# Retention values with frames on the partitions, two Strassen pairs in the in-projection, six blocks per retention head, two plain blocks ahead of HGRN

### What does this kernel compute?

```python
h = _rms_norm(x, g_pre_mix)
z = h @ w_in                                  # (1152, 1024) @ (1024, 10240)
q_a, k_a, v_a, g_a, q_b, f_b, i_b, g_b, m_a, m_b = _split_cols(z)   # ten parts of 1024

qa = _rope(q_a, pos); ka = _rope(k_a, pos) * RET_DK ** -0.5
o_a, s_ret_new = _retention(qa, ka, v_a, s_ret, chunk)              # per head
y_a = (silu(g_a) * _head_rms(o_a)) @ w_a

f = lb + (1 - lb) * sigmoid(f_b)
o_b, s_hg_new = _hgrn2(q_b, 1 - f, i_b, log(f), s_hg, block)
y_b = (silu(g_b) * _head_rms(o_b)) @ w_b

x = x + _rms_norm((sigmoid(m_a) * y_a + sigmoid(m_b) * y_b) @ w_out, g_post_mix)
u = square(relu(_rms_norm(x, g_pre_ffn) @ w_up))
x = x + _rms_norm(u @ w_down, g_post_ffn)
# retention, per chunk:  out = (q k^T * dmat) v + (q * xi) S ;  S = dec * S + (k * zeta)^T v
```

### Which lines change?

The 80 blocks of the in-projection are dealt out anew. The eight V blocks of retention become 18 tiles ahead of the heads, each of 128 frames by 512 columns, with the frames stationary and the weights moving; the result has frames on the partitions and goes to a scratch of its own, so that the V transposes and the copy of V out of PSUM are no longer in the head. Four more blocks (K and gate of head 0) are made as two Strassen pairs, with the functions that the up-projection uses, now called with a pair number. Two blocks come first (before: eight), each retention head runs under six blocks (18 slots) with its first tile in slot 7 (before: 8), two blocks without head work stand between the last retention head and HGRN, and HGRN has its five per head. The stores of states and the loads of the next retention head are reordered in SyncE's program. At the end of the up-projection SyncE issues the first loads of the down-projection ahead of the store of the second last pair.

```diff
-RET_SLOTS = 8 * NC
+RET_BLOCKS = 6
+RET_SLOTS = RET_BLOCKS * NC
-RA = 8
+RA = 7
-R_GATE = (8, 9, 14)
+R_GATE = (7, 8, 13)
+GAP = 2
+NZ = 3 - GAP // 2
+NP = NZ + NQ - NPL
+VT = 2 * NT
-        ZV = sb("ZV", [P, 2, T], F32, pr)
+        ZV = sb("ZV", [P, NT, RD], F32, pr)
-        NRB = 10 * KT
+        NRB = 2 + RET_BLOCKS * RH + GAP + HG_BLOCKS * HH
+        NHB = NRB - HG_BLOCKS * HH
 # SyncE
+            for s in range(NZ):
+                if s + 2 < NZ:
...
+                if s == NZ - 1:
+                    sp.wait_ge(uo_lo, op_base(s) + 7 - NZ % 2 * 7)
+                    load_w(2)
+                    load_w(3)
+                if s:
+                    z_pair_store(s - 1)
+            sp.wait_ge(up_mm, 14 * NZ - 2)
+            sp.wait_ge(uo_lo, op_base(NZ - 1) + 7)
+            sp.dma_start(CS[:, :, :], a["c_rope"]).then_inc(c_in, 16)
...
+            load_rq(0)
             for h in range(RH):
-                for j in range(8):
-                    n = 8 + 8 * h + j
+                for j in range(RET_BLOCKS):
+                    n = 2 + RET_BLOCKS * h + j
                     load_w(n + 2)
...
+                if h < RH - 1:
+                    z_stored(RET_BLOCKS * h + 7 - 2 * NZ)
+                    sp.wait_ge(R.o_full, 9 * h + 8)
+                    load_rq(h + 1)
+                else:
+                    z_stored(26 - 2 * NZ)
+                    ret_mixed(sp)
+                    load_q(0)
                 sp.wait_ge(R.st_ev, 16 * h + 9)
...
+                ret_store(h, 2)
+            for n in range(NHB - GAP, NHB):
+                load_w(n + 2)
+                store_z(n - 1)
...
-            ret_mixed(sp)
-            z_stored(38)
-            load_q(0)
...
-                if q > NPL:
+                if NPL < q < NQ - 1:
                     uq_store(q - 1)
...
             uq_load(0)
             wq_load(0, 1)
             uq_load(1)
-            sp.wait_ge(up_mm, 14 * (NQ - NPL))
+            uq_store(NQ - 2)
+            sp.wait_ge(up_mm, 14 * NP)
 # TensorE
-            with pe.Fori(1, 4) as m:
-                for p in range(2):
-                    for c in range(NC):
-                        gemm(2 * m + p, m, p, c)
+            def v_tile(i):
+
+                g, t = divmod(i, NT)
+                bank, ts = psum[VB[i % 3]], slice(t * P, (t + 1) * P)
...
+                for k in range(KT):
+                    v = 4 * g + k // 2
+                    hi, lo = VW[V_SLOT[v]]
+                    if t == 0 and k % 2 == 0:
+                        pe.wait_ge(wc_lo, v + 1)
+                    pe.matmul(bank[:, :], XH[:, k, ts], hi[:, k % 2, :], start=(k == 0), stop=False)
+                    pe.matmul(bank[:, :], XH[:, k, ts], lo[:, k % 2, :], start=False, stop=False)
+                    last = pe.matmul(bank[:, :], XL[:, k, ts], hi[:, k % 2, :], start=False, stop=(k == KT - 1))
...
+            for i in range(VT):
+                v_tile(i)
...
+            for s in range(NZ):
+                strassen(s)
+            pe.wait_ge(v_ev, VT)
+            pe.wait_ge(up_a, 8 * NZ)
+            pe.wait_ge(up_d, 6 * NZ)
...
                 for e in range(2):
-                    pe.transpose(PT[:, e * P:(e + 1) * P], ZV[:, e, s], ident[:, :])
-                for e in range(2):
-                    last = pe.transpose(PT[:, (2 + e) * P:(3 + e) * P], KR[:, e, s], ident[:, :])
+                    last = pe.transpose(PT[:, e * P:(e + 1) * P], KR[:, e, s], ident[:, :])
...
-                last = pe.matmul(PO[:, 0:RD], at[:, :], kv[:, 0, :], start=True, stop=(t == 0), skip_group_check=True)
+                last = pe.matmul(PO[:, 0:RD], at[:, :], zv, start=True, stop=(t == 0), skip_group_check=True)
...
-                    gemm(8 + 8 * h + j, 4 + 4 * h + j // 2, j % 2, c)
+                    gemm(2 + RET_BLOCKS * h + j, None, j % 2, c)
...
+            for n in range(NHB - GAP, NHB):
+                for c in range(NC):
+                    gemm(n, None, n % 2, c)
-            pe.wait_ge(R.kv, 9 * RH + 1)
+            pe.wait_ge(R.kv, 8 * RH + 1)
 # ScalarE
+            def v_hi(v):
...
+                copy(VW[V_SLOT[v]][0], v_raw(v)).then_inc(wc_hi, 1)
+            def v_take(i):
...
+                copy(VST[i % 2][:, :], psum[VB[i % 3]][:, :]).then_inc(v_ev, 1)
...
-                if t < NT - 1:
-                    copy(KVT[t % 2][:, 0, :], PT[:, 0:RD])
-                    act.activation(KVT[t % 2][:, 1, :], PT[:, RD:2 * RD], ACT.Copy, scale=ZETA).then_inc(R.kv, 1)
-                else:
-                    copy(KVT[t % 2][:, 0, :], PT[:, 0:RD]).then_inc(R.kv, 1)
+                act.activation(KVT[t % 2][:, 1, :], PT[:, 0:RD], ACT.Copy, scale=ZETA).then_inc(R.kv, 1)
 # VectorE, retention heads
-                    if s in (0, 1, 3):
+                    if s < 3:
...
-                    if s == 4:
+                    if s == 3:
                         dve.wait_ge(R.in_[1], 16 * h + 16)
                         for c in range(NC):
                             rotate_k0(c)
 # VectorE, between the branches
+            for n in range(NHB - GAP, NHB):
+                wlo_block(n + 1, (n + 1) % 2)
             ret_done(dve)
-            wlo_block(41, 1)
+            dve.wait_ge(c_in2, 48)
             forget(0)
             prep_q(0, 0, 0)
+            wlo_block(NHB + 1, 1)
             prep_q(0, 0, 1)
```

More of the change, by code:

```diff
@@ L394, in up_raw, with pair_slot, pair_in, first @@
             return as_block(UW[(2 * q + e) % 4])
-        def op_raw(q, i):
-            ra, rb = up_raw(q, 0), up_raw(q, 1)
+        def pair_slot(s, e):
+            return (2 * s + e + 2) % 4 if s < NZ else (2 * (s - NZ + NPL) + e) % 4
+        def pair_in(s, e):
+            return 16 * ((8 + 2 * s + e) // 4 + 1 if s < NZ else
+                         RAWS[pair_slot(s, e)] + (s - NZ + NPL) // 2 + 2)
+        RAWS = [sum((v + 2) % 4 == k for v in range(8)) + sum((2 * s + e + 2) % 4 == k for s in range(NZ) for e in range(2))
+                for k in range(4)] + [NT, NT, 0, 0]
+        ZST2 = [16 * sum((s - NZ) % 2 == x for s in range(NZ)) for x in range(2)]
+        def first(s):
+            return s < NZ
+        def op_base(s):
+            return (4 if s < NZ else 8) + 7 * s
+        def t_base(s):
+            return (4 if s < NZ else 8) + 4 * s
+        def a_base(s):
+            return (0 if s < NZ else PLAIN) + 8 * s
+        VB = (1, 7, 0)
+        VW = [(t[:, 0, :, :], t[:, 1, :, :]) for t in (*VA, VD)] + \
+            [(WHI[1][:, :, :].rearrange("p (a k) n -> p a (k n)", a=2), WLO[1][:, :, :].rearrange("p (a k) n -> p a (k n)", a=2))]
+        V_SLOT = (0, 1, 2, 3, 4, 0, 1, 2)
+        def v_raw(v):
+            return UW[(v + 2) % 4][:, :].rearrange("p (a n) -> p a n", a=2)
+        def op_raw(s, i):
+            ra, rb = as_block(UW[pair_slot(s, 0)]), as_block(UW[pair_slot(s, 1)])
             return (ra[:, 0:4, :], ra[:, 4:8, :], TB[:, :, :], rb[:, 0:4, :], ra[:, 0:4, :], rb[:, 4:8, :],
@@ L508, in _ @@
+            v_load(0)
+            v_load(1)
+            sp.wait_ge(w_lo, 1)
+            v_load(2)
+            sp.wait_ge(w_lo, 2)
+            v_load(3)
             for s in (*R.u_st, R.sr_st, *R.s8_st, *H.u_st, H.sr_st, *H.s8_st):
                 sp.sem_inc(s, 16)
-            for n in range(8):
-                if n >= 2:
-                    load_w(n + 2)
-                if n:
-                    store_z(n - 1)
-            for h in range(RH):
-                for j in range(8):
-                    n = 8 + 8 * h + j
-                    load_w(n + 2)
-                    store_z(n - 1)
+            sp.wait_ge(wc_lo, 1)
@@ new lines, in _ @@
+            v_load(4)
+            sp.wait_ge(wc_lo, 2)
+            v_load(5)
+            sp.wait_ge(wc_lo, 3)
+            v_load(6)
+            sp.wait_ge(wc_lo, 4)
+            v_load(7)
+            store_z(0)
+            store_z(1)
+            for i in range(VT):
+                v_store(i)
+                if i == 1:
+                    sp.wait_ge(wc_lo, 5)
+                    z_w(0, 0)
+                if i == NT - 1:
+                    sp.wait_ge(wc_lo, 6)
+                    z_w(0, 1)
+                if i == NT:
+                    sp.wait_ge(wc_lo, 7)
+                    z_w(1, 0)
+                    sp.wait_ge(wc_lo, 8)
+                    z_w(1, 1)
@@ new lines, in ret_z, with load_rq @@
+            def ret_z(h, g):
+                return zs[8 * h + 2 * g:8 * h + 2 * g + 2].rearrange("e p t -> p e t")
+            def load_rq(h):
+                sp.dma_start(HC[:, 0:2 * P], a["c_ret"][h, :, 0:2 * P]).then_inc(R.in_[0], 16)
+                sp.dma_start(ZQ[:, :, :], ret_z(h, 0)).then_inc(R.in_[0], 16)
+            for i in range(2):
+                sp.wait_ge(z_st[i], 16)
+            load_rq(0)
+            for h in range(RH):
+                for j in range(RET_BLOCKS):
+                    n = 2 + RET_BLOCKS * h + j
+                    load_w(n + 2)
+                    if n >= 3:
+                        store_z(n - 1)
```

(240 more changed lines are left out.)

391 lines of the change are left out of this document (176 added, 215 removed).

### What did one profiled run look like?

How to read it: one execution, slowest core, us unless ns; L and a number is a source line. 1 busy time by engine, 2 the same in 40 slices (tenths; PEclk the granted TensorE clock), 3 DMA queues, 4 the chain that set the end, 5 groups by cost and what they waited for, 6 DMA issues and landing times.

```text
span 2387.3 us, 36928 instructions
## 1 busy us (share of the span) xinstructions
PE 2359.0 (99%) x14312; PEld 2232.9 (94%) x14312; DVE 1317.0 (55%) x2452; ACT 795.8 (33%) x1508; POOL 482.5 (20%) x732
## 2 busy tenths in 40 slices
PE   8999999999999999999999999999999999999998
PEld 8999999999999999999999999988999998888886
DVE  4153524334276676667567425546755555777675
ACT  4133232323222322222322423333555554332333
POOL 1021212102165365456537000010000000000001
PEclk9999999999999999999999999999999999999999
DMA  5252625344334324323423633323334336533424
GB/s 178 94 187 77 220 89 193 119 166 151 111 117 131 116 88 140 124 83 120 144 97 108 230 121 123 106 100 98 120 135 153 126 128 235 199 111 127 167 71 141
DMA packets 250559, 319.09 MB, mean 134 GB/s; under 512 B 9140, under 2 KB 193848, under 8 KB 250296
## 3 DMA queue, kind: packets, MB, share of 16 engines
q1 hardware_dynamic: 249992, 315.66, 39.1%
q0 software_dynamic: 432, 1.57, 0.4%
HBM read 205.53 MB, written 111.67 MB: 133 GB/s over the span
## 4 chain that ended last, share of the span: by engine, by line
PE 72%; issue 11%; DVE 10%; DMA 3%; POOL 2%; SPq 1%; ACT 0%; DVEq 0%; POOLq 0%; ACTq 0%
PE bank L782 10%; PE bank L784 10%; PE bank L783 10%; PE bank L1148 5%; PE bank L1150 5%; PE bank L1149 5%; PE bank L1141 4%; PE bank L1140 4%; PE bank L1138 4%; PE bank L1086 1%; PE bank L1085 1%; PE bank L1087 1%; PE bank L973 1%; DVE PP L1830 1%; DVE QE L1827 1%
## 5 line engine op out<-in xcount | busy, mean ns | idle before, releaser
L782 PE MATMUL bank<-XH,WHI 128*128 128x384 f32 x2256 | 770.1, 341 | 0.6 <-issue 0.6
L784 PE MATMUL bank<-XH,WLO 128*128 128x384 f32 x2256 | 755.5, 335 | 0.0
L783 PE MATMUL bank<-XL,WHI 128*128 128x384 f32 x2256 | 755.1, 335 | 0.0
L782 PEld LDWEIGHTS bank<-XH,WHI 128*128 128x128 f32 x2256 | 424.5, 188 | 4.8 <-issue 2.6
L783 PEld LDWEIGHTS bank<-XL,WHI 128*128 128x128 f32 x2256 | 424.5, 188 | 0.8
L784 PEld LDWEIGHTS bank<-XH,WLO 128*128 128x128 f32 x2256 | 424.1, 188 | 0.0
L1214 ACT ACTIVATE ZST<-bank 128x384 f32<-128x384 f32 x240 | 117.6, 491 | 522.7 <-PE bank L784 513.5
L1651 DVE TENSOR_TENSOR WLO<-WRAW,WHI 128x1024 fp32r<-128x1024 f32 x100 | 125.0, 1250 | 187.4 <-ACT WHI L1214 183.0
L1148 PE MATMUL bank<-WSH,USH 128*128 128x512 f32 x448 | 176.5, 394 | 4.7 <-DVE USL L2096 4.7
L1150 PE MATMUL bank<-WSH,USL 128*128 128x512 f32 x448 | 176.2, 393 | 0.0
L1149 PE MATMUL bank<-WSL,USH 128*128 128x512 f32 x448 | 176.1, 393 | 0.0
(11 more groups left out here) (260 smaller groups left out, 4485.6 us busy)
## 6 DMA issues: line engine op xcount, KB each, us to landing
scratch_z<-ZST SPq DMA_DIRECT2D x80, 576.0 KB, 3.1
WRAW<-in_w_in SPq DMA_DIRECT2D x80, 512.0 KB, 3.9
UOP<-scratch_uq SPq DMA_DIRECT2D x28, 1024.0 KB, 7.6
HZ<-scratch_z SPq DMA_DIRECT2D x32, 576.0 KB, 5.1
WRAW<-in_w_up SPq DMA_DIRECT2D x32, 512.0 KB, 5.3
scratch_uq<-U SPq DMA_DIRECT2D x16, 1024.0 KB, 3.9
WQ<-in_w_down SPq DMA_DIRECT2D x16, 1024.0 KB, 5.0
scratch_uq<-SU SPq DMA_DIRECT2D x16, 768.0 KB, 5.5
```

The source lines that it names most:

```text
L782: pe.matmul(psum[c][:, 0:CH], WHI[p][:, k, :], XH[:, k, s], start=(k == 0), stop=False)
L783: pe.matmul(psum[c][:, 0:CH], WHI[p][:, k, :], XL[:, k, s], start=False, stop=False)
L784: last = pe.matmul(psum[c][:, 0:CH], WLO[p][:, k, :], XH[:, k, s], start=False, stop=(k == KT - 1))
```

### How fast was the old version?

| what | value |
|---|---|
| time, median of 3 runs | 2387.55 us |
| time of the profiled execution | 2389.2 us |
| its span in the trace | 2387.3 us |
| TensorE (PE) busy | 2359.0 us, 99% |
| VectorE (DVE) busy | 1317.0 us, 55% |
| ScalarE (ACT) busy | 795.8 us, 33% |
| GpSimd (POOL) busy | 482.5 us, 20% |
| DMA | 319.09 MB, mean 134 GB/s |
| mean granted TensorE clock | 0.997 of full speed |
| TensorE busy from 124 to 660 us (retention) | 535.13 of 536.00 us |
| TensorE busy from 660 to 1230 us (HGRN, first part) | 565.39 of 570.00 us |

### What was expected?

TensorE was taken to bound the kernel, busy 99% of the span. The terms summed to -19.3 us, with 3 us given back for small new waits, for a forecast of 2371 us, range 2361 to 2386 us.

### Faster or slower?

Change in run time: -0.69%.

The changed kernel takes 2372.2 us, the median of four runs (2371.06 to 2373.03), beside 2388.45 us for the kernel before, measured beside it: a ratio of 0.9931, with a 95% interval of 0.9919 to 0.9944. That is 16.2 us faster (13 to 19 us by the interval). The profiled execution's span went from 2387.3 to 2370.2 us.

What follows compares the result with a forecast made beforehand.

Steps and rivals of the forecast that it cites:

- The V transposes: Retention tiles: 36 pairs of V transposes leave TensorE, 0.21 us each, counted as -7.7 us.
- The V products: V blocks on TensorE: same number of columns before and after (576 matmuls of 384, 432 of 512), counted as nothing.
- The two Strassen pairs: In-projection: two pairs replace four plain blocks, 22.4 us a pair where a plain pair takes 25.0 us, together -5.2 us.
- The wait ahead of HGRN: TensorE's 3.17 us wait for GpSimd and some 2.9 us of lower clock, both expected to go: -6.1 us.
- The earlier loads of the down-projection: Ahead of the down-projection TensorE waits 4.70 us; loads start earlier but splits still follow the last products: only -1.8 us.
- The drain between the Strassen pairs and the first head: On TensorE ahead of the first retention head: an added cost, estimated at +1.5 us.
- A reserve of 3 us for new waits in the shorter heads: Retention heads: 3 us of the summed gain given back for small new waits.
- The strongest way to a slower kernel: Four retention heads each wait at K's rotation as HGRN did: 24 us, kernel 2395 us; chance of slower 0.11.

### Why was the prediction right, and which term was mis-sized?

The forecast was 2371 us, 16 us faster, and the time is 2372.2 us, 16.2 us faster. The main cause is as forecast: TensorE is busy 99% of the time before and after, so work taken off it comes back as time. By the trace such work is 7.7 us of V transposes and 3.8 us of V tiles and Strassen pairs, 11.5 us of the 17.1 us between the two profiled executions; shorter waits are most of the rest. The largest piece is the 72 V transposes of the retention tiles: with them put back alone, the distance of two tiles grew from 7.22 to 7.44 us, the retention heads by 7.6 us, and the kernel took 2378.2 us.

Point by point:

- The V transposes were put at 7.7 us (36 pairs at 0.21 us are 7.6). Put back, they cost 7.6 us in the trace.
- The V products, the same columns in fewer and wider matmuls, were put at nothing. They cost 0.6 us more: 432 matmuls of 512 columns take 100.5 us, 576 of 384 columns come to 99.9 us at 0.1735 us each.
- The two Strassen pairs were put at 5.2 us of gain. They take 44.7 us where four plain blocks come to 50.0; a third pair in place of the two plain blocks took 22.2 us instead of 25.0.
- The wait ahead of HGRN was the mis-sized term. TensorE waited 3.17 us for the preparation of HGRN's first tile and then ran at the lower clock. The step read "Two blocks without head work are about 25 us in which this preparation can end, so I expect both to go: -6.1 us". The blocks came, but the preparation did not start under them, and the step had not looked at where its first operation stands. ScalarE works its program in order, and the sigmoid that begins the preparation stood behind the evacuation of the second block: it began at 644.4 us, and VectorE was idle 11.5 us until then. The first wait fell only from 3.17 to 1.25 us, and TensorE then met a new wait of 2.22 us, with some matmuls at the lower clock behind it. The shorter first wait gives 1.9 us and the stretch from there to W_out 0.6 us, so about 2.5 us and not 6.1. With the sigmoid alone moved into the second block, both waits went and the kernel took 2365.7 us, 6.5 us less. The two blocks were not without worth: with them taken away (made as a third Strassen pair), everything else from the first head to W_out took 6.4 us more.
- The earlier loads of the down-projection were put at 1.8 us. TensorE's wait fell by 1.9 us (4.70 to 2.80). Another 0.9 us came inside the down-projection, although a new wait of 2.01 us for the last frames' operand stands there; how much of it is the clock, which stayed up in this execution, is not shown. With the store put back ahead of the loads the wait was 4.41 us and the kernel took 2374.3 us.
- The drain between the Strassen pairs and the first head, where the program has TensorE wait until their results are taken, was put at 1.5 us, and it is 0.86 us.
- A reserve of 3 us for new waits in the shorter heads was hardly needed: 0.84 us in the first head, for a weight split, while the four waits of 0.22 us at the heads' ends of before are gone. The strongest way to a slower kernel, a wait of each retention head for its K (2395 us), did not come about: no such wait stands in the trace.

So the sum came out close partly by luck, because two errors met: HGRN gave 3.6 us less than forecast, and the heads cost 3 us less than the reserve.

The Trainium skill, on the page "TensorE: Matmul & The Clock Gate" (section "Architectural detail: the array is 16× 32×32, not 1× 128×128"), says that ScalarE and VectorE are strict first-in, first-out. The trace agrees: the loads of HGRN's inputs were issued at 602.0 us, yet the sigmoid began only at 644.38 us, right behind the evacuation begun at 643.99 us; with the sigmoid ahead of that evacuation in the program it began at 631.26 us.

### What carries over to other kernels?

Where one engine is full, count what leaves its program by the distance of two starts in the timeline; that sum held to within 0.1 us for the transposes here. Filler work placed ahead of a wait helps as far as the chain that ends the wait can start under it: look where the chain's first operation stands in its own engine's program. Here it stood behind the last evacuation of the filler, and moving it gave 6.5 us more. After a wait is shortened, look one step further along the same chain for the next one.

### What did the runs show of the hardware?

Wider matmuls gained little here: starts are 0.133 us apart at 288 columns, 0.174 at 384 and 0.233 at 512 in the V tiles, that is 0.46, 0.45 and 0.45 ns a column. The 512-column matmuls of the down-projection started 0.227 us apart from 1999.8 to 2009.1 us, 0.44 ns a column, so the width alone does not set the distance. The Strassen form, with seven eighths of the columns, saves 10.5% of a pair's time and not 12.5%.

The clock behind a wait is not fixed by the wait's length. The wait of 2.80 us at the down-projection was followed by starts 0.23 us apart (the 2.4 GHz level) in the changed kernel's profile. With the V transposes put back, the same wait was followed by a first matmul of 0.76 us and starts 0.43 us apart (the 1.2 GHz level):

```profile
2006.96 0.76 PE L1329 MATMUL bank<-WSH,USH 128*128 128x512 f32 x1 [2.80 <-DVE USL L2399]
```

With HGRN's first sigmoid alone moved forward, and with the two plain blocks made as a third Strassen pair, the lower clock followed it too. In HGRN matmuls 0.32 us apart came 1.8 us after a wait of 2.22 us ended in the changed kernel. The Trainium skill, on the page "TensorE: Matmul & The Clock Gate" (section "What's actually happening"), says that one kernel measures a different number of matmuls at the lower clock from run to run, at the kernel's start. No kernel here was profiled twice, and these waits stand late in it; that the kernels differ behind one and the same wait fits what the page says, and no run here shows more.
